# A hybrid attention and mLSTM block on eight cores: low parts moved from GpSimd to VectorE, and the order around the merge and the first FFN group

**Profile.** The page is one execution under the profiler, slowest core; times in us unless marked ns, Lnnn a source line. Parts: engine busy times, 40 slices in busy tenths (PEclk is TensorE's granted clock), DMA queues, the critical chain, the costliest instruction groups (busy, mean ns, idle before and its releaser), DMA issues.

```text
span 422.9 us, 5119 instructions; the slowest of 8 cores (417.6 to 422.9 us)
## 1 busy us (share of the span) xinstructions
PE 408.4 (97%) x2019; PEld 335.1 (79%) x2019; DVE 275.2 (65%) x313; ACT 220.7 (52%) x257; POOL 101.2 (24%) x68
## 2 busy tenths in 40 slices
PE   8799999999999999999988999999998999999996
PEld 7588878888888898888777888997554888888885
DVE  3570562906995228790397688428568999999971
ACT  3667715411121525033785777317555997887750
POOL 1150530010202203985094444334000000000000
PEclk9999999999999999999997999999999999999999
DMA  7999540031111137301457454676697999999941
GB/s 189 321 318 302 209 151 6 2 99 50 51 50 51 50 108 241 99 2 50 133 186 227 141 194 163 170 232 208 239 296 265 302 344 349 341 309 330 337 158 50
DMA packets 22288, 77.45 MB, mean 183 GB/s; under 512 B 2772, under 2 KB 3300, under 8 KB 22264
## 3 DMA queue, kind: packets, MB, share of 16 engines
q1 hardware_dynamic: 21816, 76.77, 55.7%
q0 software_dynamic: 304, 0.35, 0.3%
q10 hardware_dynamic: 144, 0.00, 0.0%
HBM read 76.52 MB, written 0.52 MB: 182 GB/s over the span
## 4 chain that ended last, share of the span: by engine, by line
PE 79%; DVE 10%; DMA 6%; issue 1%; ACT 1%; SPq 0%; DVEq 0%; ACTq 0%
PE PS L431 7%; PE PS L433 7%; PE PS L432 7%; DMA W_raw<-w_slots 4%; PE PS L446 3%; PE PS L444 3%; PE PS L445 3%; PE PS L841 3%; PE PS L843 3%; PE PS L842 3%; PE PS L495 3%; PE PS L497 3%; PE PS L496 3%; PE PS L715 3%; PE PS L639 3%; DVE W_lo L412 3%
## 5 line engine op out<-in xcount | busy, mean ns | idle before, releaser
L914 ACT ACTIVATE W_hi<-W_raw 128x1024 fp32r<-128x1024 f32 x113 | 116.7, 1056 | 81.1 <-PE PS L446 19.6
L412 DVE TENSOR_TENSOR W_lo<-W_raw,W_hi 128x1024 fp32r<-128x1024 f32 x84 | 99.7, 1228 | 36.9 <-ACT W_hi L914 36.6
L412 POOL TENSOR_TENSOR W_lo<-W_raw,W_hi 128x1024 fp32r<-128x1024 f32 x29 | 74.8, 2587 | 120.0 <-ACT W_hi L914 120.0
L431 PE MATMUL PS<-W_hi,actT_hi 128*128 128x512 f32 x128 | 49.9, 390 | 0.0
L433 PE MATMUL PS<-W_hi,actT_lo 128*128 128x512 f32 x128 | 49.8, 389 | 0.0
L432 PE MATMUL PS<-W_lo,actT_hi 128*128 128x512 f32 x128 | 49.8, 389 | 0.0
L841 PE MATMUL PS<-W_hi,h_hi 128*128 128x512 f32 (+1 forms) x96 | 36.5, 381 | 1.4 <-DVE W_lo L412 1.4
L843 PE MATMUL PS<-W_hi,h_lo 128*128 128x512 f32 (+1 forms) x96 | 35.8, 373 | 0.0
L842 PE MATMUL PS<-W_lo,h_hi 128*128 128x512 f32 (+1 forms) x96 | 35.7, 371 | 0.0
L431 PEld LDWEIGHTS PS<-W_hi,actT_hi 128*128 128x128 f32 x128 | 24.0, 188 | 5.7 <-issue 0.8
L432 PEld LDWEIGHTS PS<-W_lo,actT_hi 128*128 128x128 f32 x128 | 24.0, 188 | 5.0
(11 more groups left out here) (256 smaller groups left out, 768.6 us busy)
## 6 DMA issues: line engine op xcount, KB each, us to landing
W_raw<-w_slots SPq DMA_DIRECT2D x125, 512.0 KB, 8.4
X<-x SPq DMA_DIRECT2D x8, 512.0 KB, 13.0
xT<-x_by_dim SPq DMA_DIRECT2D x7, 512.0 KB, 8.4
W_raw<-w_slots SPq DMA_DIRECT2D x2, 256.0 KB, 4.2
g_ffn_bc<-g_ffn SPq DMA_DIRECT2D x1, 512.0 KB, 4.3
x_own<-x SPq DMA_DIRECT2D x1, 512.0 KB, 7.6
G_raw<-w_gates SPq DMA_DIRECT2D x1, 448.0 KB, 8.7
real_rows<-real SPq DMA_DIRECT2D x1, 272.0 KB
```

What stands on the lines that cost most here:

```text
L412: return engine.tensor_tensor(lo, raw(n), hi.bitcast(F32), ALU.subtract)
L431: pe.matmul(PS[:, t, :], actT_hi[:, k, tok], hi[:, cols], start=k == 0, stop=False)
L914: act.activation(parts(n)[0], raw(n), ACT.Copy).then_inc(hi_set, 1)
```

**Old kernel.**

- time, median of 3 runs: 425.56 us (423.52 to 426.25)
- the profiled execution, its time: 424.72 us
- its span, slowest core: 422.9 us (all cores: 417.6 to 422.9)
- granted clock of the cores: 0.991 (the slowest core) to 1.0 (the fastest)
- TensorE busy: 408.4 us, 97%
- VectorE, ScalarE, GpSimd busy: 275.2, 220.7, 101.2 us
- low parts on VectorE: 84, 1228 ns each
- low parts on GpSimd: 29, 2587 ns each

**Computes.**

```python
def hybrid_mixer(x, ...):
    h = rms_norm(x, g_mix)
    (qa, ka, va, fa, qb, kb, vb, ib, fb, ob, ga, gb) = jnp.split(h @ w_in, split_points, axis=-1)
    qa, ka = rms_norm(qa heads, g_q_fox), rms_norm(ka heads, g_k_fox)
    ya = fox_attention(qa, ka, va, log_sigmoid(fa + b_fox_f))      # 8 heads of 64, causal, with forget gates
    qb, kb = jnp.split(causal_conv_silu(concatenate([qb, kb]), conv_w, conv_b), 2, axis=-1)
    hb = mlstm_chunkwise(qb, kb, vb, ib + b_mlstm_i, log_sigmoid(fb + b_mlstm_f))   # 4 heads of 128
    yb = head_layer_norm(hb, g_mlstm_h) * jax.nn.sigmoid(ob)
    merged = jax.nn.sigmoid(ga) * (ya @ w_fox_out) + jax.nn.sigmoid(gb) * (yb @ w_mlstm_out)
    return merged @ w_o

def reference(x, ...):                    # x is [1, 1024, 1024] float32
    x = x + hybrid_mixer(x, ...)
    h = rms_norm(x, g_ffn)
    return x + (jax.nn.silu(h @ w_gate) * (h @ w_up)) @ w_down      # hidden width 2816
```

**Change tried.** The low parts of ob, ga, gb0 and gb1 go from GpSimd to VectorE. In a head of attention, VectorE now makes the next head's keys' low part and one weight's low part directly after the row maxima; the exponents' arguments of the mLSTM weights come last. The mLSTM variance is made by ScalarE (four squares with a bias and a sum), and mean and scale are applied head by head. Low parts of w_o lie between the two branches' merges. The first FFN group's gate and up weights are stored by halves of rows, and both first halves are used before the second ones. In the last FFN group the turn of the hidden values comes one slot of w_down earlier. Renamed slot numbers and counts that follow from this are left out here.

```diff
@@ -79,11 +79,23 @@
 _unit("wo", "w_o", 0, D_MODEL)
 for _g in range(len(FF_GROUPS) + 1):
     if _g < len(FF_GROUPS):
-        _unit(f"gate{_g}", "w_gate", _g * BLOCK, FF_GROUPS[_g])
-        _unit(f"up{_g}", "w_up", _g * BLOCK, FF_GROUPS[_g])
+        if _g == 0:
+            for _half in range(2):
+                for _name in ("gate", "up"):
+                    _unit(f"{_name}0_{_half}", f"w_{_name}", 0, BLOCK, _half * D_MODEL // 2, D_MODEL // 2)
+        else:
+            _unit(f"gate{_g}", "w_gate", _g * BLOCK, FF_GROUPS[_g])
+            _unit(f"up{_g}", "w_up", _g * BLOCK, FF_GROUPS[_g])
     if _g > 0:
         _unit(f"down{_g - 1}", "w_down", 0, D_MODEL, (_g - 1) * BLOCK, FF_GROUPS[_g - 1])
 N_SLOTS = len(SLOTS)
+FFN = FIRST["gate0_0"]
+
+
+def hidden_at(name, g, s):
+    if g == 0:
+        return FIRST[f"{name}0_{s // 2}"] + s % 2
+    return FIRST[f"{name}{g}"] + s
 
 
 OUT_PARTS = ((0, BLOCK), (BLOCK, BLOCK // 2), (BLOCK + BLOCK // 2, BLOCK // 2))
@@ -138,7 +150,7 @@
         return False
     if n < FIRST["kb"] or n == FIRST["qa"] + 3:
         return n in POOL_SINGLE
-    return True if n >= FIRST["ob"] else n % 2 == 1
+    return n < FIRST["ob"] and n % 2 == 1
 
 
 ON_POOL = [_on_pool(n) for n in SPLIT]
@@ -853,11 +863,12 @@
                 hidden_slot("gate", 0, 0, 0)
                 turn_h2(1)
                 hidden_slot("gate", 0, 0, 1)
-                hidden_slot("up", 0, 2, 0)
+                for s in range(2):
+                    hidden_slot("up", 0, 2, s)
                 pe.wait_ge(h2_lo_set, 2)
                 for s in range(2, 4):
                     hidden_slot("gate", 0, 0, s)
-                for s in range(1, 4):
+                for s in range(2, 4):
                     hidden_slot("up", 0, 2, s)
 
             def turn_a(g):
@@ -894,9 +905,9 @@
                 if g >= 2:
                     pe.wait_ge(glu_b, g - 1)
                 hidden("up", g, 2 + g % 2)
-                down(g - 1, range(2 if g == groups - 1 else 4))
+                down(g - 1, range(1 if g == groups - 1 else 4))
             turn_a(groups - 1)
-            down(groups - 2, range(2, 4))
+            down(groups - 2, range(1, 4))
             down_last(groups - 1)
 
 
@@ -1083,11 +1094,15 @@
             fill_gate(3)
 
             act.activation(stat[:, 1, TT:TT + 1], eps_col[:], ACT.Sqrt).then_inc(table_in, 1)
-            split_hi(FIRST["fox"] + 2)
-            act.wait_ge(ml_step, 12)
+            act.wait_ge(ml_step, 9)
+            for j in range(ML_HEADS):
+                act.activation(hsq[:, j, :], hb[:, j, :], ACT.Square, bias=h_stat[:, 2, j:j + 1],
+                               accum_out=h_stat[:, 3, j:j + 1]).then_inc(ml_sq, 1)
+            act.wait_ge(ml_sq, ML_HEADS)
             act.activation(h_stat[:, 4, :], h_stat[:, 3, :], ACT.Sqrt, bias=eps_col[:],
                            scale=1.0 / ML_DIM).then_inc(ml_root, 1)
-            split_hi(FIRST["fox"] + 3)
+            for n in range(FIRST["fox"] + 2, FIRST["fox"] + 4):
+                split_hi(n)
             act.wait_ge(yb_turn, 1)
             act.activation(ybT[:].rearrange("p k t -> p (k t)"), PS[:, 6, :], ACT.Copy).then_inc(ybT_set, 1)
             for n in range(FIRST["wo"], FIRST["wo"] + 2):
@@ -1108,9 +1123,9 @@
 
             mix_hi(0)
             split_hi(FIRST["wo"] + 3)
-            split_hi(FIRST["gate0"])
+            split_hi(FFN)
             mix_hi(1)
-            for n in range(FIRST["gate0"] + 1, FIRST["gate0"] + 4):
+            for n in range(FFN + 1, FFN + 4):
                 split_hi(n)
 
             def x2_squares(c):
@@ -1119,9 +1134,9 @@
                                accum_out=ffn_stat[:, c:c + 1]).then_inc(x2_sq, 1)
 
             h2_part(0)
-            split_hi(FIRST["up0"])
+            split_hi(FFN + 4)
             x2_squares(0)
-            split_hi(FIRST["up0"] + 1)
+            split_hi(FFN + 5)
             x2_squares(1)
             h2_part(1)
 
@@ -1389,7 +1404,7 @@
 
             dve.wait_ge(qb_step, 2 + 4 * TAPS)
             dve.tensor_scalar(qbT[:], qbT[:], 0.25 * ML_DIM ** -0.5, None, ALU.mult).then_inc(qb_step, 1)
-            lo(*unit("ob"))
+            lo(*unit("ob", 0, 3))
 
 
             def y_out(h):
@@ -1414,9 +1429,8 @@
                                          qT_aug[0:FOX_DIM, part].rearrange("p h t -> p (h t)").bitcast(F32),
                                          ALU.mult, ALU.subtract).then_inc(qT_set, 1)
                 dve.tensor_copy(qT_both[0:FOX_DIM, part], qT_aug[0:FOX_DIM, part]).then_inc(qT_set, 1)
-            for h in range(FOX_HEADS):
-                dve.wait_ge(score_mm, h + 1)
-                dve.tensor_reduce(nmax[:, h:h + 1], banks(2, 2), AX_X, ALU.max, negate=True).then_inc(nmax_set, 1)
+            lo(FIRST["ob"] + 3)
+            def weight_args(h):
 
                 j, half = divmod(h, 2)
                 part = slice(half * TT // 2, (half + 1) * TT // 2)
@@ -1425,15 +1439,23 @@
                 if half:
                     dve.wait_ge(w_arg, 3 * j + 2)
                     dve.tensor_tensor(wT[:, j, OWN, :], wT[:, j, OWN, :], mask_ml[:], ALU.add).then_inc(w_arg, 1)
+
+            for h in range(FOX_HEADS):
+                dve.wait_ge(score_mm, h + 1)
+                dve.tensor_reduce(nmax[:, h:h + 1], banks(2, 2), AX_X, ALU.max, negate=True).then_inc(nmax_set, 1)
+                if h + 1 < FOX_HEADS:
+                    keys_lo(h + 1)
+                lo(*FILL_NEXT[FILL_AT[h]:FILL_AT[h] + 1])
                 if h:
                     y_out(h - 1)
-                if h + 1 < FOX_HEADS:
-                    keys_lo(h + 1)
                 dve.wait_ge(probT_mm, h + 1)
                 if h >= 2:
                     dve.wait_ge(y_mm, h - 1)
                 dve.tensor_copy(probT[:, h % 2].rearrange("p b q -> p (b q)"), banks(4, 2)).then_inc(probT_set, 1)
+                lo(*FILL_NEXT[FILL_AT[h] + 1:FILL_AT[h + 1]])
+                weight_args(h)
             y_out(FOX_HEADS - 1)
+            lo(*FILL_NEXT[FILL_AT[FOX_HEADS]:])
 
 
             def weigh(h):
@@ -1446,11 +1468,14 @@
 
             weigh(0)
             weigh(1)
+            lo(FIRST["gb1"])
             dve.wait_ge(yT_hi, 1)
             dve.tensor_tensor(yfT_lo[:].rearrange("p k t -> p (k t)"), PS[:, 6, :],
                               yfT_hi[:].rearrange("p k t -> p (k t)").bitcast(F32), ALU.subtract).then_inc(yT_lo, 1)
             weigh(2)
+            lo(FIRST["gb1"] + 1)
             weigh(3)
+            lo(FIRST["gb1"] + 2)
 
             dve.scalar_tensor_tensor(og[:], t_ob[:], 1.0, g_ml_bc[:], ALU.add, ALU.mult).then_inc(og_set, 1)
             def two_heads(b):
@@ -1477,22 +1502,17 @@
                 dve.tensor_tensor(hb[:, pair, :], two_heads(b)[:, :, 0:ML_DIM], by_head(h_stat[:, 1, pair], 2),
                                   ALU.mult).then_inc(ml_step, 1)
 
-            lo(FIRST["fox"])
             dve.wait_ge(ml_step, 7)
             dve.tensor_reduce(h_stat[:, 2, :], hb[:], AX_X, ALU.add).then_inc(ml_step, 1)
             dve.wait_ge(ml_step, 8)
             dve.tensor_scalar(h_stat[:, 2, :], h_stat[:, 2, :], -1.0 / ML_DIM, None, ALU.mult).then_inc(ml_step, 1)
-            dve.wait_ge(ml_step, 9)
-            dve.tensor_tensor(hb[:], hb[:], by_head(h_stat[:, 2, :], ML_HEADS), ALU.add).then_inc(ml_step, 1)
-            dve.wait_ge(ml_step, 10)
-            dve.tensor_tensor(hsq[:], hb[:], hb[:], ALU.mult).then_inc(ml_step, 1)
-            dve.wait_ge(ml_step, 11)
-            dve.tensor_reduce(h_stat[:, 3, :], hsq[:], AX_X, ALU.add).then_inc(ml_step, 1)
-            lo(FIRST["fox"] + 1)
+            lo(FIRST["gb1"] + 3, FIRST["fox"], FIRST["fox"] + 1)
             dve.wait_ge(ml_root, 1)
             dve.reciprocal(h_stat[:, 5, :], h_stat[:, 4, :]).then_inc(ml_step, 1)
-            dve.wait_ge(ml_step, 13)
-            dve.tensor_tensor(hb[:], hb[:], by_head(h_stat[:, 5, :], ML_HEADS), ALU.mult).then_inc(ml_step, 1)
+            dve.wait_ge(ml_step, 10)
+            for j in range(ML_HEADS):
+                dve.tensor_scalar(hb[:, j, :], hb[:, j, :], h_stat[:, 2, j:j + 1], h_stat[:, 5, j:j + 1], ALU.add,
+                                  ALU.mult).then_inc(ml_step, 1)
             dve.wait_ge(ml_step, 14)
             dve.wait_ge(og_set, 1)
             dve.scalar_tensor_tensor(yb[:].rearrange("p h n -> p (h n)"), hb[:].rearrange("p h n -> p (h n)"), 0.5, og[:],
@@ -1527,12 +1547,14 @@
                                          ALU.subtract).then_inc(mT_lo_set, 1)
 
             fox_branch(0)
+            lo(FIRST["wo"])
             branches(0)
+            lo(FIRST["wo"] + 1)
             fox_branch(1)
             mix_lo()
-            lo(*unit("wo", 0, 2))
+            lo(FIRST["wo"] + 2)
             branches(1)
-            lo(*unit("wo", 2, 4))
+            lo(FIRST["wo"] + 3, *range(FFN, FFN + 4))
 
 
             dve.wait_ge(x_own_in, 16)
@@ -1556,15 +1578,14 @@
                                   ALU.subtract).then_inc(h2_lo_set, 1)
 
```

(12 more changed lines are left out.)

**Predicted.** TensorE, busy for 97% of the span, was taken to bound the kernel, so only its waits and lower clock could go. 2 + 2 + 1.2 + 1.4 + 0.5 = 7.1 us off 425.56 gave 418.5 us, range 413 to 424.5 us.

**After the run.** The kernel now needs 1.2% less time.

The changed kernel takes 419.31 us (418.93 to 420.39, 4 runs) against 424.64 us for the kernel before in the same comparison: 0.9875 of it, with a 95% interval from 0.9843 to 0.9908. It is faster by 1.25%. In some executions of either kernel the cores of one die show a much lower granted clock and take 4 to 12% longer; every ratio here is of the other executions.

A forecast was written before the change was run, and what follows sets the result against it.

The forecast's parts named there:

- The waits for the keys: In attention, the keys' low part directly behind the maxima removes 2 of 2.4 us of TensorE's waits.
- The clock: Early in attention, the granted clock of 0.79 over 10 us costs about 2.1 us; 2 us counted as gained.
- VectorE's load, the strongest way to the other side: Attention: VectorE falls behind, TensorE waits about 1.2 us per head, loses clock; some 431 us; slower by over 1%: chance 0.10.
- the variance: In the mLSTM, ScalarE's variance is as long as VectorE's three passes, so it gives zero.
- The merge: TensorE waits 1.7 us for output weights' low parts; making w_o's first one between branches gains 1.2 us.
- The first FFN group and the last turn: In the first FFN group, four low parts made early save 1.4 us; the last turn moved up gives 0.5 us.

**Why the prediction was right, and where it missed.**

The forecast was 418.5 us and a gain of 7.1 us; measured were 419.31 us and a gain of 5.3 us.

**The main cause.** The larger part of the gain comes from this: GpSimd no longer makes low parts while attention runs. VectorE's operations with all operands in SBUF had been stretched beside them (an argument of the mLSTM weights, 128x512, took 1306 ns in the kernel before and takes 683 ns now), and TensorE waited for what lay behind. With those low parts alone put back on GpSimd, attention's stretch went from 45.15 to 51.45 us and the kernel took 1.0097 of the time before instead of 0.9875. With the arguments' old place in VectorE's program alone put back, attention took 45.25 us and the kernel 0.9855. So it is the move and not the place of the arguments; the rest of the new order in attention was not put back by itself. Beside GpSimd the new order is worse than the old by 4 us (51.45 against 47.4 us), as the stretched arguments then stand ahead of the next head's maxima.

The Trainium skill, SBUF — State Buffer, section "Who interferes with whom", calls the port pair that the two engines share an exclusive lock. It says that a VectorE instruction with two SBUF inputs contends with a GpSimd instruction that reads SBUF, and that one with at most one SBUF input, outside the two-port modes, doesn't. The traces agree: the argument, with two SBUF inputs, took 683 ns without GpSimd's low parts and 2024 ns beside them, one of them ending only 0.55 us after GpSimd's operation; the maxima, which read PSUM, took 1213 to 1218 ns throughout.

**The waits for the keys, forecast as 2 us: right.** Attention is shorter by 2.25 us, of which 0.2 us come back in the stretch behind it.

**The clock, forecast as 2 us: right in kind, too large by the runs at hand.** In the profiled execution before, two of eight cores had a stretch of lower clock in attention, behind a long wait of TensorE, and took 50.5 and 50.6 us there against 47.4 us. After, the most is 46.9 us. The time is that of the slowest core, so 3 us hung on those two cores there; the median over the cores gains the same 5.3 us without them, helped by 1.15 us of an earlier start that the change doesn't explain. The executions without a profile, which have no stages but each core's span and mean granted clock, bear out the kind. The mean clock was 0.993 or less on 32 of 160 cores with the kernel before, on 13 of 56 with GpSimd's low parts put back, and on 7 of 192 with the changed kernel and the variants that keep them on VectorE. The slowest core lay 3.0 us above the median core before, 2.3 us with the low parts put back and 2.1 us in the others (means of 20, 7 and 24 executions). So an estimate of what the clock gave is 3.0 - 2.1 = 0.9 us, and not 2 us.

**VectorE's load, the strongest way to the other side: it didn't come.** VectorE is busy for 46.41 of 48 us of attention on the fastest core, against 41.11 us before on a core at full clock, and TensorE waits for exponentials only 0.7 to 1.0 us on seven cores and 2.2 us on the eighth, which is the one with 46.9 us of attention. VectorE got 24.6 us of work, but its busy time rose by 10.7 us between the slowest cores. Its own operations became short again: between two cores at full clock the arguments took 4.9 us less in all, the casts of the queries 2.3 us, the masks 2.1 us and one scaling of 128x512 2.1 us. Another 1.7 us went to ScalarE with the variance, which was forecast to cost and give nothing: the stretches of the mLSTM kept their length (27.35 and 27.3 us).

**The merge, forecast as 1.2 us from low parts of the output weight made earlier: the step that failed.** The gain was there: from the last gate filling to the first product with w_o it went from 16.05 to 14.26 us (a core at full clock each), 1.8 us, and TensorE's waits for low parts there fell from 1.7 to 0.5 us, the 1.2 us that were forecast. From there to the FFN it went from 13.75 to 15.36 us, and 1.6 us were lost. The forecast priced the wait that making the first FFN group's low parts early takes away, and not what the fifth of them waits for itself: it stands in VectorE's program ahead of the residual's low part, its high part isn't ready, VectorE stood 2.9 us and TensorE 1.8 us. With the two exchanged, the stretch from the last gate filling to the FFN fell by 2.1 us; with the whole first group as before, by 1.9 us. The merge thus gave 0.1 us net.

**The first FFN group and the last turn, forecast as 1.4 and 0.5 us: right by their own stretch.** The wait of 1.4 us is gone and the FFN is shorter by 1.75 us; the turn's share was not measured by itself. But the first group's gain is paid for by the wait ahead of it: with the old group put back, the FFN took 1.35 us more and the stretch ahead of it 1.9 us less than in a run with the new one on the same chip.

**What the forecast left out.** The FFN's weights arrive at 312 to 348 GB/s (the changed kernel's core 3), with transfers busy throughout. ScalarE's waits for slots in the FFN were 0 to 4.8 us per core before and 1.3 to 7.5 us after, and TensorE's for hidden values at its end 0 to 1.1 us. In the run with the arguments' old place, which has the same FFN code, they were 5.2 to 8.7 us and 0.8 to 2.5 us, and the FFN took 99.25 us instead of 97.35 us. With half of the weights left out both waits are gone and the FFN takes 97.2 us. So the stream costs this FFN 0.15 us in one case and 2.05 us in another. It did not take back what was saved ahead of it: with the residual's low part made before the fifth slot's, 0.95 us were gained with the whole stream and 0.7 us with half of it. The Trainium skill, DMA: Bandwidth & Descriptors, section "Specifications", gives about 358 GB/s as the limit of memory for one core; the rates in the traces lie just below.

The sum by what was measured: 2.25 - 0.2 in attention, 0.1 in the merge, 1.75 in the FFN are 3.9 us on a typical core. With about 0.9 us for the clock on the slowest core that is 4.8 us of the 5.3 us; the rest is within what the start differs by from core to core. The forecast gain was 1.8 us too large, and two terms were mis-sized: the clock by about 1.1 us and the merge by 1.1 us. The others came out at 2.05 us for 2 and 1.75 us for 1.9.

**What to carry to other kernels.**

Before work is left on GpSimd because it is "free" there, look at the means of VectorE's operations by shape beside it: two times the usual length for those with all operands in SBUF (here 1306 against 683 ns) means that the work is paid for on VectorE, and then the whole of it may be cheaper there even at 97% load. When an operation is moved up in an in-order program, look up when its own operand will be ready and what of the critical chain stands behind it: an early place is a loss if the engine stands there. And compare a stretch with a run on the same chip before a difference is put down to the edit: of the 3.05 us by which the FFN seemed to grow when two operations ahead of it were exchanged, 1.9 us were there without the exchange.

**What the runs showed of the hardware.**

- A cast of 64x512 between SBUF tiles on VectorE took 2.63 us beside a low part on GpSimd, and 0.42 us without; a subtraction of 128x1024 with both operands in SBUF took 1228 ns on VectorE and 2589 ns on GpSimd.
- The clock did not follow the waits alone. In the kernel before, TensorE on core 6 waited 0.73, 0.72 and 1.69 us before three of its first groups of products, and then had a granted clock of 0.79 over 10 us, with 128x512 products of 630 ns instead of 390 ns. Core 3 waited 0.74, 0.71 and 1.69 us at the same places and kept 1.00. With GpSimd's low parts put back, core 3 stood 7.7 us in attention in pieces of up to 2.0 us and kept 1.00 as well. What decides between these cores is left open.
- The same FFN code took 97.35 us (97.1 to 98.6) in one profiled run and 99.25 us (98.3 to 101.5) in another, with transfers busy at 0.97 to 1.02 in both from 320 to 395 us, and 97.2 us (97.1 to 97.4) with half the stream. So the difference lies in the stream and not in the engines. That it is the chip is likely, but not shown: the chip of the first run is not known.
